# Up stages of two feed-forward blocks: the two output tiles of a weight chunk multiplied in turns

**Profiler page.** How to read it: one execution, slowest core, us unless ns; L and a number is a source line. 1 busy time by engine, 2 the same in 40 slices (tenths; PEclk the granted TensorE clock), 3 DMA queues, 4 the chain that set the end, 5 groups by cost and what they waited for, 6 DMA issues and landing times.

```text
span 1039.5 us, 14888 instructions
## 1 busy us (share of the span) xinstructions
PE 1004.3 (97%) x5976; PEld 855.5 (82%) x5976; DVE 652.8 (63%) x830; ACT 472.3 (45%) x616; POOL 53.4 (5%) x97
## 2 busy tenths in 40 slices
PE   5999999999999999998999999999989999999997
PEld 3478877789899998888888888899867988888885
DVE  1278888447579777446687863554454668776455
ACT  3356444583256555313535442456542453544342
POOL 1121000000000000001000000100000100000000
PEclk9999999999999999998999999999957999999999
DMA  9863374755266455432755565164402275555511
GB/s 352 329 244 127 135 268 163 295 208 203 85 259 240 167 200 191 173 122 85 280 202 202 190 214 198 55 245 162 162 1 81 67 279 202 202 198 197 184 69 40
DMA packets 27522, 189.08 MB, mean 182 GB/s; under 512 B 3056, under 2 KB 3312, under 8 KB 5456
## 3 DMA queue, kind: packets, MB, share of 16 engines
q1 hardware_dynamic: 26192, 184.23, 48.2%
q0 software_dynamic: 1136, 4.06, 1.3%
q10 hardware_dynamic: 144, 0.07, 0.0%
HBM read 187.31 MB, written 1.05 MB: 181 GB/s over the span
## 4 chain that ended last, share of the span: by engine, by line
PE 85%; DVE 8%; ACT 2%; DMA 1%; issue 1%; POOL 1%; SPq 0%; DVEq 0%; POOLq 0%; ACTq 0%
PE acc L1004 18%; PE acc L1005 9%; PE acc L621 9%; PE acc L622 9%; PE acc L623 9%; PE acc L624 5%; PE acc L626 5%; PE acc L625 5%; PE acc L762 5%; DVE XN L1823 3%; PE acc L817 3%; DVE wlo L1629 2%; DMA early<-in_early 1%; PE acc L788 1%; PE acc L745 1%
## 5 line engine op out<-in xcount | busy, mean ns | idle before, releaser
L1629 DVE TENSOR_TENSOR wlo<-raw,whi 128x2048 fp32r<-128x2048 f32 x136 | 310.5, 2290 | 157.4 <-ACT whi L1225 157.0
L1225 ACT CAST whi<-raw 128x2048 fp32r<-128x2048 f32 x136 | 256.9, 1907 | 137.3 <-PE acc L623 77.1
L1004 PE MATMUL acc<-x_parts,whi 128*128 128x512 f32 x800 | 280.7, 395 | 0.0
L1005 PE MATMUL acc<-x_parts,wlo 128*128 128x256 f32 x800 | 224.3, 280 | 0.0
L1004 PEld LDWEIGHTS acc<-x_parts,whi 128*128 128x128 f32 x800 | 150.0, 187 | 34.7
L1005 PEld LDWEIGHTS acc<-x_parts,wlo 128*128 128x128 f32 x800 | 151.2, 189 | 0.0
L624 PE MATMUL acc<-x_parts,whi 128*128 128x256 f32 x448 | 129.1, 288 | 1.1 <-DVE FULL L1785 1.1
L626 PE MATMUL acc<-x_parts,wlo 128*128 128x256 f32 x448 | 127.3, 284 | 0.0
L625 PE MATMUL acc<-x_parts,whi 128*128 128x256 f32 x448 | 127.3, 284 | 0.0
L621 PE MATMUL acc<-whi,h_hi 128*128 128x512 f32 x264 | 103.3, 391 | 0.0
L623 PE MATMUL acc<-whi,h_lo 128*128 128x512 f32 x264 | 102.8, 389 | 0.0
(11 more groups left out here) (268 smaller groups left out, 1281.0 us busy)
## 6 DMA issues: line engine op xcount, KB each, us to landing
raw<-in_stream SPq DMA_DIRECT2D x164, 1024.0 KB, 4.9
early<-in_early SPq DMA_DIRECT2D x8, 1024.0 KB, 12.9
X<-in_x SPq DMA_DIRECT2D x2, 512.0 KB, 5.5
G<-in_ctx SPq DMA_DIRECT2D x1, 1024.0 KB, 7.0
bc<-in_g_ffn_post POOLq DMA_DIRECT2D x2, 512.0 KB, 4.2
MX<-in_bias POOLq DMA_DIRECT2D x1, 1024.0 KB, 6.7
out<-X SPq DMA_DIRECT2D x4, 256.0 KB, 2.0
bc<-in_final_g POOLq DMA_DIRECT2D x1, 512.0 KB, 4.1
```

What stands on the lines that cost most here:

```text
L1004: pe.matmul(bank, w[0][:, k, o * P:(o + 1) * P], xs[:, k, :], start=(k == 0), stop=False)
L1005: mm = pe.matmul(bank[:, T:2 * T], w[1][:, k, o * P:(o + 1) * P], xhi[:, k, :], start=False, stop=(k == KD - 1))
L1225: act.copy(whi[si_slot][:, :], raw[raw_slot][:, :]).then_inc(s["hi_done"], 1)
L1629: dve.tensor_tensor(wlo[slot][:, :], raw[raw_slot][:, :], whi[slot][:, :], ALU.subtract)\
```

**Timings so far.**

| | before |
|---|---|
| timed runs | 1041.64 to 1041.87 us, median 1041.7 |
| the profiled execution, time / span | 1041.21 us / 1039.5 us |
| PE busy | 1004.3 us, 97% of the span, 5976 matmuls |
| PEld, DVE, ACT busy | 855.5, 652.8, 472.3 us |
| mean granted TensorE clock | 0.977 |
| the 512-column line (L1004) | 800 matmuls, 280.7 us busy |
| the 256-column line (L1005) | 800 matmuls, 224.3 us busy |
| share of the chain that ended last | PE 85%; L1004 18%, L1005 9% |

**Task.**

```python
def conv_glu_ffn(h, w_up, dw_w, dw_b, w_down):            # up0, down0
    up = h @ w_up
    a, b = jnp.split(up, 2, axis=-1)
    a = depthwise_conv(a, dw_w, dw_b)
    return (jax.nn.gelu(a, approximate=True) * b) @ w_down

def swiglu(x, w_gate, w_up, w_down):                      # up1, down1 and up2, down2
    return (jax.nn.silu(x @ w_gate) * (x @ w_up)) @ w_down
```

**Patch.** Outside the gate chunks of up0, the loops over `o` and `k` change places. At each `k` the order is: high weights of tile 0 and of tile 1 by 512 columns, then low weights of tile 0 and of tile 1 by 256 columns. Successive matmuls write different banks. The gate chunks of up0 keep their order.

```diff
-                    for o in range(2):
-                        for k in range(KD):
-                            if norm is not None and o == 0 and k % 2 == 0:
-                                x_ready(norm, k // 2)
-                            if n == 0 and q % 2 == 0:
+                    if n == 0 and q % 2 == 0:
+                        for o in range(2):
+                            for k in range(KD):
+                                if norm is not None and o == 0 and k % 2 == 0:
+                                    x_ready(norm, k // 2)
                                 mm = product(acc[:, BANK[i + q], o * T:(o + 1) * T], xhi[:, k, :], xlo[:, k, :],
                                              w[0][:, k, o * P:(o + 1) * P], w[1][:, k, o * P:(o + 1) * P], False,
                                              k == 0, k == KD - 1)
-                                continue
-                            bank = acc[:, BANK[i + q] + o, :]
-                            pe.matmul(bank, w[0][:, k, o * P:(o + 1) * P], xs[:, k, :], start=(k == 0), stop=False)
-                            mm = pe.matmul(bank[:, T:2 * T], w[1][:, k, o * P:(o + 1) * P], xhi[:, k, :], start=False,
-                                           stop=(k == KD - 1))
+                    else:
+                        for k in range(KD):
+                            if norm is not None and k % 2 == 0:
+                                x_ready(norm, k // 2)
+                            for o in range(2):
+                                pe.matmul(acc[:, BANK[i + q] + o, :], w[0][:, k, o * P:(o + 1) * P], xs[:, k, :],
+                                          start=(k == 0), stop=False)
+                            for o in range(2):
+                                mm = pe.matmul(acc[:, BANK[i + q] + o, T:2 * T], w[1][:, k, o * P:(o + 1) * P],
+                                               xhi[:, k, :], start=False, stop=(k == KD - 1))
                     mm.then_inc(s["acc_ready"], 1)
```

**Outcome.** New time over old: 0.9971, so close to no change.

The changed kernel takes 1038.74 us (median of 20 executions), the kernel before 1041.39 us (20). The ratio is 0.9971, 95% interval 0.9960 to 0.9982: faster by 0.29%, some 3.0 us, with 1.9 to 4.1 us by the interval. The spread changed too. The executions of before lie between 1036.9 and 1044.5 us; 19 of the 20 of after lie between 1038.0 and 1039.7 us, the other at 1034.9 us.

A forecast was written before the change was run, and what follows sets the result against it. The prediction took TensorE's matmul spacing to bound the kernel where the change acts. 400 groups at 694 ns against 2 x 347 = 694 ns gave 0 us, give or take about 1 us: 1041.6 us, range 1038.5 to 1044.

The forecast's parts named there:

- What bounds the up stages: Where the change acts, TensorE is never idle and sets the time, which moves only if the spacing of matmuls moves.
- the very cost of a pair: In the up stages, a 512 and a 256 product cost 347 ns, the sum of 227 and 120, with no extra stall.
- The price of the new steps: In 400 groups of four matmuls, the new order costs 694 ns against 694 ns: 0 us, give or take about 1 us.
- No wait on the bank: At each step, the 13 ns above its columns is not a bank wait, as a tile change showed no shorter step.
- the 21 us: Fast side: up to 1600 x 13 ns would go if each step's 13 ns were a bank wait; faster had 0.15.
- The slower rival: Two 256s in a row hide weight loads worse: 6 ns a group, 2.4 us, time 1044.1 us; slower had 0.10.
- Within 0.2%: The whole kernel's time stays within 0.2% of the kernel before; chance 0.75.

**Why the prediction was wrong, and where it was right.**

**What bounds the up stages: right.** TensorE is never idle in them before or after, and what the traces show of the gain there is a change in the spacing of its matmuls.

**The step that failed: 347 ns as "the very cost of a pair" of a 512- and a 256-column product, applied to all 400 groups of two pairs.** The 347 ns was measured in the middle of up1 and multiplied over three stages. In the same trace up2 and half of the touched chunks of up0 ran the same code at 353 ns a pair: 5.65 us a chunk instead of 5.55. No row of up2 stood under the prediction. In the trace of the kernel before, even a count of products showed the difference: 117 in 20 us of up1 (the first line: length, and busy time of TensorE, its weight loads, VectorE, ScalarE and GpSimd, each with its count, then the granted clock, the DMA share and GB/s), 115 in 20 us of up2 (the second).

```profile
540.00:560.00 20.00, 20.00 (x117) 17.62 (x117) 15.17 (x12) 8.55 (x8) 0.00 (x0) 1.00 0.58 203
880.00:900.00 20.00, 20.00 (x115) 17.34 (x115) 14.98 (x12) 9.83 (x8) 0.00 (x0) 1.00 0.56 206
```

With up2's spacing the sum would have been 25 slow chunks of 50, each 0.08 us above the 5.57 us of the new order, and 25 fast ones, 0.02 us below it: about 1.5 us faster, not 0.

**The main cause of the measured gain.** It is the order of the widths, which removes a slow spacing. The alternation of 512 and 256 columns has two steady spacings, 347 and 353 ns a pair, and one and the same program takes either in up1 and in up2: up1 took 111.0 us and up2 113.1 in four traces of the kernel before, 113.1 and 111.0 in the fifth. The order 512, 512, 256, 256 showed one spacing alone, 697 ns a group (349 a pair), in both traces of the changed kernel. It is a little worse than the good spacing (+0.53 us in a stage that was fast) and better than the bad one (-1.58 us in a stage that was slow). That it is the widths and not the banks, two runs show: with that order alone, and each tile finished in one bank as before, the ratio was 0.9962 (0.9949 to 0.9976) and ten executions lay within 1.5 us; with the tiles in turns and the widths as before it was 0.9990 (0.9971 to 1.0009), and ten executions spread over 7.2 us.

**The price of the new steps: right in the sum, not in its terms.** The prediction put a group at 227 + 230 + 120 + 117 = 694 ns from other parts of the trace; it measured 697, some 1 us over 400 groups and within the "about 1 us" that was allowed for it. But the four steps measured 233, 233, 115 and 116 ns: the two behind a 512 cost 9 ns more than priced and the two behind a 256 cost 6 ns less. Prices taken from runs of equal products did not carry over to pairs of them, and that the sum came out is in part luck.

**No wait on the bank: right.** The prediction set the 21 us aside because a change of tile, and so of bank, showed no shorter step. Alternating the widths but sending each 256 to the other bank than the 512 ahead of it left both up1 and up2 slow (113.15 and 113.04 us) and gave 1.0014 (0.9999 to 1.0029). The 21 us that a bank wait would have been worth were never there.

**The slower rival, 6 ns lost in each group by two 256s in a row: half of it, and not there.** A group lost 3 ns against the good spacing, and the step from 256 to 256 took 115 ns, less than the 120 of a run of 256s; what grew most was the step from 512 to 512.

**A warning that was in the numbers.** The prediction rested on a before of 1041.64 to 1041.87 us, three executions within 0.2 us. Twenty spread over 7.7 us; at the same mean granted clock of 0.975 single executions of the kernel before took 1039.7 and 1045.2 us. "Within 0.2%" (2.1 us either way) was given 0.75, although one stage at the other spacing is worth 2.1 us.

**What stays open.** A pair of traces, one of each kernel, with the same clock in every window shows 1.3 us of gain in the up stages; the timed ratio says 3.0 us (1.9 to 4.1). Two things could fill the gap, and neither is shown to.

- Executions with both stages slow would gain 3.4 us (0.27 + 2 x 1.58). The alternating kernel with shifted banks had such a trace, but none of five traces of the kernel before did, nor the one with a single swapped group; and a mean of 3.0 us would need both slow in most executions. The times hint that they occur: of 30 executions of the kernel before on one chip, the 14 at a granted clock of 0.975 lie in three groups, six at 1039.7 to 1041.0 us, four at 1042.2 to 1043.1 and four at 1044.8 to 1045.7, some 2.3 us apart where one slow stage is worth 2.1. No trace stands behind these groups.
- A slow up1 can cost more than its own 2.1 us. In the two traces in which it alone was slow the stretch from up1 to up2 took 226.9 and 227.1 us, against 226.0 to 226.1 in the four of the kernel before with a fast up1, and the granted clock in 740 to 840 us was 0.81 instead of 0.83. With both stages slow, under shifted banks, this did not happen (226.05 us, 0.83).

The spread of 7.7 us is also wider than 4.2 us of spacings with the clock and the DMA at the start on top of them (about 1.7 us of spread in the new order). What decides the spacing at a stage's start was not found: one swapped group at the head of up1 and up2 gave up1 slow and up2 fast, which the unchanged kernel showed too, and both of these traces are from one chip that none of the other four traces of the kernel before is known to be from. In up0 no trace of the old order differed: of two touched chunks the first was slow and the second fast.

**What to carry to other kernels.**

Where TensorE is never idle, read the start-to-start distance in every stage that runs the pattern, not in one window; the same instructions ran here at 347 or 353 ns a pair. The price of a step holds for the steps around it as measured: 512 to 512 took 227 ns in a long run and 233 ns in a pair. When single executions of a kernel spread by several us at the same granted clock, compare traces of several executions stage by stage before pricing a change: a reordering may be worth its effect on which spacing can occur. And split such a change into its parts: here the one that looked like the point, other banks, did nothing that a run showed, and the order of widths alone gave a ratio of 0.9962.

**What the runs showed of the hardware.**

- Equal products in a long run go at 227 ns (512 columns, three in turn to a bank) and 120 ns (256 columns, one bank). The difference is 107 ns for 256 columns, 2.4 columns a ns; each step is 13 ns above its columns at that rate. The granted clock was 1.00 in these windows. In the changed kernel, where only two equal products follow each other, 512 to 512 took 233 ns and 256 to 256 took 115, the same with one bank or two. The Trainium skill, page "TensorE: Matmul & The Clock Gate", section "Back-to-back issue gap", gives N/2.4 + 2.5 ns for an isolated matmul, about 216 ns for 512 columns and, worked out from it as an estimate, 109 ns for 256; for 512 columns in a sustained stream it gives about 131 ns. In this kernel neither holds, and the measured steps decide.
- A pattern of two unequal products can settle in more than one cycle: one even pair of 347 ns (230 and 117 ns), or three pairs in 1.06 us. With the bank changing after every pair the fast stages took 347 ns a pair too, but in a cycle of four pairs (the step to the 256 at 230 to 233 ns, back at 113 to 118). Once in a stage it held to the end of the stage, over 20 chunks.
- A change of bank at each matmul cost nothing in clock: TensorE was busy throughout and its granted clock 1.00 in the windows of all three up stages of the changed kernel. The Trainium skill, page "TensorE: Matmul & The Clock Gate", section "A second HAM failure mode: psum-queue depth-cycling", tells of a kernel that cycled through banks, idled briefly between its groups of matmuls, and whose clock went up and down; it did not happen here, where no idle time stood ahead of these products.
- Apart from up1, up2, the first 61 us and three stretches in which the granted clock falls (about 170, 480 and 760 to 800 us), the stages agreed within 0.1 us between the traces of one kernel. A clock of 0.66 instead of 0.83 in 478 to 488 us made the way from up0's first touched product to up1 192.1 us long instead of 190.8, in two traces of the kernel before. That 1.3 us is as large as the whole effect of this change in the pair of traces with the same clock.
